# Unread products on TensorE behind the sums of four norms, in a two-block transformer kernel

## The chip, the cores and the metric

One core of a Trainium2 chip runs the whole program. The metric is the device time of one execution in microseconds (us); where several runs are given, it is their median. All data is f32. TensorE is the matrix engine, VectorE and ScalarE work elementwise, GpSimd (POOL) only clears semaphores here, and SyncE (SP) issues the loads of the weights. TensorE's clock is granted at one of two levels, 2.4 GHz (1.00 in the profile) or 1.2 GHz (0.50).

## What is computed

The input is 256 tokens of 1024 features. The first block runs two layers: a norm with shift and scale ("adaln"), projections and four kinds of attention, an output projection, again a norm, and then a dense feed-forward network (layer 0) or a mixture of 8 experts (layer 1). The second block, after a final norm of the first, has gates, an mLSTM and window attention over the same tokens and a context, an output projection, and a feed-forward network with a convolution. What matters here is the norm:

```python
def rmsnorm(x, g):
    xf = x.astype(jnp.float32)
    y = xf * lax.rsqrt(jnp.mean(xf * xf, axis=-1, keepdims=True) + EPS)
    return (y * g.astype(jnp.float32)).astype(x.dtype)

def adaln(x, g, shift, scale):
    return rmsnorm(x, g) * (1 + scale[:, None, :]) + shift[:, None, :]
```

## The kernel before, in words

Activations are kept transposed: `K.xT` and `K.hT` hold the 1024 features in 8 tiles of 128 partitions, with 256 tokens as columns. The program is a row of stages ("phases"), each a block of its own with one program for each engine; a block ends when all engines have come to its end, and only then does the next begin. The stages run in this order: start, mixer 0, norm `fnorm0`, feed-forward `ffn0`, norm `mnorm1`, mixer 1, norm `fnorm1`, routing and experts, `phase_second_load`, `phase_second_norms`, `phase_second`, norm `fnorm2`, feed-forward `ffn2`, norm `final2`.

`phase_norm` (line 435) does a norm in one chain over the engines. ScalarE squares the 8 tiles (L449). TensorE multiplies each with a matrix of ones and sums in PSUM bank 0 (L465), so that every partition has the sum of each token; the last product signals `sum`. VectorE scales and adds EPS (L472), ScalarE takes the root (L451), VectorE the reciprocal (L474) and then, for each tile, x times gain times that (L478), and ScalarE adds the shift of each tile behind it (L455). From the sum to the end of the block TensorE has no work.

`phase_second_norms` (line 2800) does the same for three sums: of x, of x times the final gain of the first block, and of the context (PSUM banks 0, 1, 2; L2849). Its chain behind the third sum is longer, as both x (L2839) and the context (L2842) are scaled and shifted.

The stage behind each norm opens with products on TensorE. `phase_ffn` (line 1269): two products of 128 of the 2816 hidden features (`do_up`, L1333; 8 k-steps each), then the gate on ScalarE and VectorE, and `do_down` (L1346) one step later. `phase_mixer`: projections by weight item (L647), the first of them `qi` with 256 columns, later one of 8 columns. `phase_second`: `gates()` (L2106), 4 groups of 8 products that load 128 columns of activations as weights and take 16 columns of the gate weights; behind them the projections (L2092).

All weights come through one ring of 7 slots of 1 MB. SyncE issues the loads in the planned order, each one when the reader of its slot (TensorE, or VectorE for the modulation weights, which it sums up beside the feed-forward and the projections) has freed it. At the end of a stage the ring holds the first items of the next.

PSUM bank 7, which the change writes, is used in `ffn0` and in other stages for short-lived rows, in the changed norms by nothing. `K.a("ident")` is the 128x128 identity and `K.a("alibi")` a table of 1536 columns of position biases with masked places at -1e30; both lie in SBUF from the first stage on.

Of the kernel before, what the change touches and what calls it, by code (L numbers as in the profile page):

```python
# [431 lines left out]
                st.issue(sp)  # L432


def phase_norm(K, name, src, dst, gain, shift, out=None, arrived=None):


    nc = K.nc
    with ExitStack() as ctx:
        s = K.signals(name)  # L440
        sq = ctx.enter_context(nc.sbuf_tensor(f"{name}_sq", [P, KT, L], F32))
        rs = ctx.enter_context(nc.sbuf_tensor(f"{name}_rs", [P, 3, L], F32))
        with nc.Block() as block:  # L443
            @block.scalar
            def _(act):
                if arrived is not None:
                    act.wait_ge(*arrived)
                for k in range(KT):
                    act.activation(sq[:, k, :], src[:, k, :], ACT.Square).then_inc(s("sq"), 1)  # L449
                act.wait_ge(s("ms"), 1)  # L450
                act.activation(rs[:, 1, :], rs[:, 0, :], ACT.Sqrt).then_inc(s("root"), 1)  # L451
                if shift is not None:
                    for k in range(KT):
                        act.wait_ge(s("y"), k + 1)
                        act.activation(dst[:, k, :], sq[:, k, :], ACT.Identity, bias=shift[:, k:k + 1])  # L455
                if out is not None:
                    act.wait_ge(s("y"), KT)
                    act.dma_start(out, dst[:]).then_inc(s("stored"), 16)
                    act.wait_ge(s("stored"), 16)

            @block.tensor
            def _(pe):
                for k in range(KT):
                    pe.wait_ge(s("sq"), k + 1)
                    mm = pe.matmul(K.ps[:, 0, 0:L], K.a("ones"), sq[:, k, :], start=(k == 0), stop=(k == KT - 1))  # L465
                mm.then_inc(s("sum"), 1)

            @block.vector
            def _(dve):
                link = Link(dve, s("chain"))  # L470
                dve.wait_ge(s("sum"), 1)
                dve.tensor_scalar(rs[:, 0, :], K.ps[:, 0, 0:L], 1.0 / D, EPS, ALU.mult, ALU.add).then_inc(s("ms"), 1)  # L472
                dve.wait_ge(s("root"), 1)
                link(dve.reciprocal(rs[:, 2, :], rs[:, 1, :]))  # L474
                dve.wait_ge(s("sq"), KT)
                for k in range(KT):
                    y = sq if shift is not None else dst
                    dve.scalar_tensor_tensor(out=y[:, k, :], in0=src[:, k, :], scalar=gain[:, k:k + 1],  # L478
                                             in1=rs[:, 2, :], op0=ALU.mult, op1=ALU.mult).then_inc(s("y"), 1)

            @block.gpsimd
            def _(pool):
                K.clear_old(pool)

            @block.sync
            def _(sp):
                K.stream.issue(sp)
# [773 lines left out]

def mixer(K, l):
    if l > 0:
        phase_norm(K, f"mnorm{l}", K.xT, K.hT, K.gain[l][:, 0, :], K.mod[l][:, 0, 0:8])
    with ExitStack() as ctx:
        phase_mixer(K, l, MixerBuffers(K.nc, ctx, l))

# [1532 lines left out]
def phase_second_norms(K, cT):  # L2800
# [5 lines left out]
    gain, shift = K.gain[2][:, 0, :], K.mod[2][:, 0, 0:8]  # L2806
    cgain, cshift = K.gain[2][:, 2, :], K.mod[2][:, 1, 0:8]
    with ExitStack() as ctx:
# [12 lines left out]
        with nc.Block() as block:  # L2821
            @block.scalar
            def _(act):
                for k in range(KT):
                    act.activation(sq[:, k, :], K.xT[:, k, :], ACT.Square).then_inc(s("sq"), 1)
                for k in range(KT):
                    act.activation(sg[:, k, :], K.xT[:, k, :], ACT.Square, scale=g1[:, k:k + 1]).then_inc(s("sg"), 1)
                act.wait_ge(s("ms"), 1)
                act.activation(root[:, 0, :], ms[:, 0, :], ACT.Sqrt).then_inc(s("root"), 1)
                act.wait_ge(K.second_in, 32)  # L2830
                for k in range(KT):
                    act.activation(sc[:, k, :], cT[:, k, :], ACT.Square).then_inc(s("sc"), 1)
                act.wait_ge(s("ms2"), 1)
                act.activation(root[:, 1, :], ms[:, 1, :], ACT.Sqrt).then_inc(s("root2"), 1)
                act.wait_ge(s("msc"), 1)
                act.activation(root[:, 2, :], ms[:, 2, :], ACT.Sqrt).then_inc(s("rootc"), 1)
                for k in range(KT):
                    act.wait_ge(s("y"), k + 1)
                    act.activation(K.hT[:, k, :], sq[:, k, :], ACT.Identity, bias=shift[:, k:k + 1])  # L2839
                for k in range(KT):  # L2840
                    act.wait_ge(s("yc"), k + 1)
                    act.activation(cT[:, k, :], sc[:, k, :], ACT.Identity, bias=cshift[:, k:k + 1])  # L2842

            @block.tensor
            def _(pe):
                for bank, src, name in ((0, sq, "sq"), (1, sg, "sg"), (2, sc, "sc")):
                    for k in range(KT):
                        pe.wait_ge(s(name), k + 1)
                        mm = pe.matmul(K.ps[:, bank, 0:L], K.a("ones"), src[:, k, :], start=(k == 0), stop=(k == KT - 1))  # L2849
                    mm.then_inc(s("sum"), 1)  # L2850

            @block.vector
            def _(dve):
                link = Link(dve, s("chain"))
                dve.wait_ge(s("sum"), 1)
                dve.tensor_scalar(ms[:, 0, :], K.ps[:, 0, 0:L], 1.0 / D, EPS, ALU.mult, ALU.add).then_inc(s("ms"), 1)
                dve.wait_ge(s("root"), 1)
                link(dve.reciprocal(inv[:, 0, :], root[:, 0, :]))
                link(dve.tensor_tensor(t[:, 0, :], inv[:, 0, :], inv[:, 0, :], ALU.mult))
                dve.wait_ge(s("sum"), 2)  # L2860
                link(dve.scalar_tensor_tensor(out=t[:, 1, :], in0=K.ps[:, 1, 0:L], scalar=1.0 / D, in1=t[:, 0, :],
                                              op0=ALU.mult, op1=ALU.mult))
                dve.tensor_scalar(ms[:, 1, :], t[:, 1, :], 1.0, EPS, ALU.mult, ALU.add).then_inc(s("ms2"), 1)
                dve.wait_ge(s("sg"), KT)
                for k in range(KT):
                    x1 = dve.scalar_tensor_tensor(out=K.xT[:, k, :], in0=K.xT[:, k, :], scalar=g1[:, k:k + 1],
                                                  in1=inv[:, 0, :], op0=ALU.mult, op1=ALU.mult)
                link(x1)
                dve.wait_ge(s("root2"), 1)
                link(dve.reciprocal(inv[:, 1, :], root[:, 1, :]))  # L2870
                for k in range(KT):
                    dve.scalar_tensor_tensor(out=sq[:, k, :], in0=K.xT[:, k, :], scalar=gain[:, k:k + 1],
                                             in1=inv[:, 1, :], op0=ALU.mult, op1=ALU.mult).then_inc(s("y"), 1)
                    if k == 0:
                        dve.wait_ge(s("sum"), 3)
                        dve.tensor_scalar(ms[:, 2, :], K.ps[:, 2, 0:L], 1.0 / D, EPS, ALU.mult, ALU.add)\
                            .then_inc(s("msc"), 1)
                dve.wait_ge(s("rootc"), 1)
                link(dve.reciprocal(inv[:, 2, :], root[:, 2, :]))
                for k in range(KT):  # L2880
                    dve.scalar_tensor_tensor(out=sc[:, k, :], in0=cT[:, k, :], scalar=cgain[:, k:k + 1],
                                             in1=inv[:, 2, :], op0=ALU.mult, op1=ALU.mult).then_inc(s("yc"), 1)

            @block.gpsimd
            def _(pool):
                K.clear_old(pool)

            @block.sync
            def _(sp):
                K.stream.issue(sp)  # L2890
# [12 lines left out]
def build(nc, A, outT):  # L2903
    with ExitStack() as ctx:
        K = Kit()
# [30 lines left out]

        phase_start(K, A)
        mixer(K, 0)
        phase_norm(K, "fnorm0", K.xT, K.hT, K.gain[0][:, 1, :], K.mod[0][:, 0, 24:32])
        phase_ffn(K, "ffn0", K.mod[0][:, 0, 40:48], beside=K.ada_ffn)  # L2940
        mixer(K, 1)
        phase_norm(K, "fnorm1", K.xT, K.hT, K.gain[1][:, 1, :], K.mod[1][:, 0, 24:32])
        moe(K, A)
        second_mixer(K, A)
        phase_norm(K, "fnorm2", K.xT, K.hT, K.gain[2][:, 1, :], K.mod[2][:, 0, 24:32])
        fw, fb = K.v("fconv_w"), K.v("fconv_b")
        NF = FF // P
        phase_ffn(K, "ffn2", K.mod[2][:, 0, 40:48],
# [115 lines left out]
```

## Time and profile before

| | us |
|---|---|
| median of 3 runs | 2394.5 (2391.95 to 2398.47) |
| the profiled execution | 2399.57 |
| its span, first to last instruction | 2397.8 |
| TensorE busy in it | 2130.0 (89%) |
| VectorE busy | 688.9 (29%) |
| ScalarE busy | 459.3 (19%) |
| mean granted clock of TensorE | 0.951 |

A record is one instruction as the profiler saw it. One f32 product leaves two matmul records and two weight loads. Ends of matmuls are modelled, so that records overlap by a little: the spacing from start to start tells how fast TensorE goes. In the order of time, consecutive instructions of one line are merged into one row, and brackets tell how long the engine was idle before it and what released it. "PEq" is TensorE's own sequencer: it waited at the end of a block for the other engines.

### The profile page before, as it was taken

The numbers are of one execution on the slowest core, as the hardware profiler recorded it, in microseconds if no ns is written. First come the engines' busy times: TensorE is split into PE (matmuls) and PEld (weight loads), VectorE is DVE, ScalarE is ACT, GpSimd is POOL, SyncE is SP. The second block draws the span as 40 slices with busy tenths as digits, with TensorE's granted clock in tenths as the row PEclk, the third lists the DMA queues.
The fourth block names the chain that finished last, engine by engine and source line by source line (L and its number), as shares of the span: only waits on it lengthen the run. The fifth ranks groups of instructions, "written<-read, shape, count | busy, mean of one in ns | idle before, by whom it ended". The sixth has DMA issues, their size and how long they took to land. (4 is left out here: it accounts for less than half of the span.)

```text
span 2397.8 us, 32495 instructions
## 1 busy us (share of the span) xinstructions
PE 2130.0 (89%) x13656; PEld 1401.3 (58%) x13657; DVE 688.9 (29%) x1250; ACT 459.3 (19%) x948; POOL 0.2 (0%) x4
## 2 busy tenths in 40 slices
PE   5898899989987997998987879988899799789997
PEld 2687688867875443444432325432454687568886
DVE  1574334226621110020121211111202564731112
ACT  1231100013322111111111211111212313620001
POOL 0000000000000000000000000000000000000000
PEclk7999999989987998999999999999999799999999
DMA  8564567636332984877979999979997264024440
GB/s 323 208 210 142 192 252 248 241 112 204 123 104 83 354 303 169 291 278 276 340 258 405 399 405 357 350 247 408 377 358 276 74 252 157 1 88 141 158 158 18
DMA packets 221675, 559.94 MB, mean 234 GB/s; under 512 B 12752, under 2 KB 111824, under 8 KB 212048
## 3 DMA queue, kind: packets, MB, share of 16 engines
q1 hardware_dynamic: 214528, 547.26, 62.9%
q10 hardware_dynamic: 6992, 10.33, 1.3%
q8 instruction: 133, 2.18, 0.4%
q14 instruction: 22, 0.18, 0.0%
HBM read 556.50 MB, written 1.05 MB: 233 GB/s over the span
## 5 line engine op out<-in xcount | busy, mean ns | idle before, releaser
L1333 PE MATMUL ps<-hT,ring 128*128 128x256 f32 x1408 | 317.0, 384 | 21.5 <-PEq L443 13.7
L1333 PEld LDWEIGHTS ps<-hT,ring 128*128 128x128 f32 x1408 | 270.0, 193 | 64.8 <-issue 17.0
L1683 PE MATMUL ps<-ring,experts_xg 128*32 128x256 f32 x4608 | 269.4, 387 | 27.4 <-issue 14.2
L1885 DVE TENSOR_TENSOR experts_h<-experts_h,experts_u 128x1024 f32<-128x1024 f32 (+1 forms) x64 | 67.0, 1088 | 679.5 <-ACT experts_h L1847 679.5
L1683 PEld LDWEIGHTS ps<-ring,experts_xg 128*32 128x32 f32 x4608 | 155.1, 112 | 135.7 <-issue 38.7
L1676 PE MATMUL ps<-ring,experts_xg 128*64 128x512 f32 (+1 forms) x768 | 161.2, 557 | 48.6 <-DMA ring<-in_moe_w 26.3
L1690 PE MATMUL ps<-ring,experts_xg 128*128 128x512 f32 x352 | 160.4, 609 | 17.3 <-issue 14.1
L1740 PE MATMUL ps<-ring,experts_hT 128*32 128x512 f32 x1152 | 170.0, 593 | 0.0
L1346 PE MATMUL ps<-ffn_h,ring 128*128 128x256 f32 x704 | 159.0, 379 | 0.0
L647 PE MATMUL ps<-hT,ring 128*128 128x256 f32 (+1 forms) x704 | 143.3, 391 | 9.7 <-PEq L443 6.8
L1346 PEld LDWEIGHTS ps<-ffn_h,ring 128*128 128x128 f32 x704 | 133.7, 190 | 18.1
L1676 PEld LDWEIGHTS ps<-ring,experts_xg 128*64 128x64 f32 x768 | 52.9, 139 | 153.1 <-issue 99.8
L647 PEld LDWEIGHTS ps<-hT,ring 128*128 128x128 f32 (+1 forms) x704 | 112.4, 177 | 37.4 <-issue 17.4
L1847 ACT ACTIVATE experts_h<-ps 128x1024 f32<-128x1024 f32 (+1 forms) x64 | 55.2, 915 | 399.6 <-PE ps L1683 163.2
L1690 PEld LDWEIGHTS ps<-ring,experts_xg 128*128 128x128 f32 x352 | 67.1, 195 | 104.5 <-issue 101.6
L1740 PEld LDWEIGHTS ps<-ring,experts_hT 128*32 128x32 f32 x1152 | 46.2, 110 | 110.0 <-issue 107.1
L1731 PE MATMUL ps<-ring,experts_hT 128*64 128x512 f32 x288 | 69.1, 603 | 17.9 <-DMA ring<-in_moe_w 17.9
L1890 DVE COPY experts_hT<-ps 128x1024 f32<-128x1024 f32 x24 | 29.4, 1225 | 152.5 <-PE ps L1712 152.5
L1406 DVE TENSOR_TENSOR ffn_h<-ffn_g,ps 128x256 f32<-128x256 f32 x44 | 18.5, 421 | 173.6 <-ACT ffn_g L1367 163.0
L1850 ACT ACTIVATE experts_hT<-ps 128x1024 f32<-128x1024 f32 x24 | 24.6, 1024 | 219.6 <-DVE experts_hT L1890 219.6
L1843 ACT ACTIVATE experts_u<-ps 128x1024 f32<-128x1024 f32 (+1 forms) x32 | 29.3, 917 | 191.2 <-PE ps L1683 89.7
L294 DVE SCALAR_TENSOR_TENSOR ffn_acc<-ring,silu_c,ffn_acc 128x2048 f32<-128x2048 f32 x28 | 65.8, 2349 | 0.5
(413 smaller groups left out, 2237.3 us busy)
## 6 DMA issues: line engine op xcount, KB each, us to landing
ring<-in_moe_w SPq DMA_DIRECT2D x336, 1024.0 KB, 6.3
ring<-in_ada_w SPq DMA_DIRECT2D x48, 1024.0 KB, 7.0
ring<-in_w_in SPq DMA_DIRECT2D x33, 1024.0 KB, 7.4
ring<-in_ffn_w SPq DMA_DIRECT2D x33, 1024.0 KB, 10.4
ring<-in_w_ada SPq DMA_DIRECT2D x24, 1024.0 KB, 7.4
ring<-in_w_up SPq DMA_DIRECT2D x22, 1024.0 KB, 5.0
ring<-in_w_out SPq DMA_DIRECT2D x12, 1024.0 KB, 7.1
ring<-in_w_down SPq DMA_DIRECT2D x11, 1024.0 KB, 4.8
```

The source lines that it names most:

```text
L294: x = dve.scalar_tensor_tensor(out=acc, in0=w, scalar=c, in1=acc, op0=ALU.mult, op1=ALU.add)
L647: mm = pe.matmul(K.ps[c * rows:(c + 1) * rows, j % 2, 0:width], lhsT(k), rhs(k), start=(k == 0), stop=(k == KT - 1))
L1333: mm = pe.matmul(up(i, j), w[:, k, (i % CT) * P:(i % CT + 1) * P], K.hT[:, k, :], start=(k == 0), stop=(k == KT - 1))
L1346: mm = pe.matmul(K.ps[:, f // 2, (f % 2) * L:(f % 2 + 1) * L], w[:, i % CT, f * P:(f + 1) * P], h[:, i % 2, :], start=(i == 0 and f % 2 == ...
L1676: mm = pe.matmul(K.ps[64 * j:64 * j + 64, 4, 0:w_ // 2], xg[:, k, 0:64], w[:, kk, j * w_ // 2:(j + 1) * w_ // 2], start=first, stop=last)
L1683: mm = pe.matmul(K.ps[32 * j:32 * j + 32, 4 + r // 2, (r % 2) * 256:(r % 2 + 1) * 256], xg[:, k, 32 * t:32 * t + 32], w[:, kk, 256 * c:256 ...
L1690: mm = pe.matmul(K.ps[:, 4 + 2 * T + c, :], xg[:, k, T * P:(T + 1) * P], w[:, kk, 512 * c:512 * (c + 1)], start=first, stop=last)
L1731: mm = pe.matmul(K.ps[64 * j:64 * j + 64, 0, :], src[:, 0, c0:c0 + 64], w[:, q % CT, j * 512:(j + 1) * 512], start=first, stop=last, skip_ ...
L1740: mm = pe.matmul(K.ps[32 * t:32 * t + 32, half, :], src[:, 0, c0:c0 + 32], w[:, q % CT, half * 512:(half + 1) * 512], start=first, stop=la ...
L1847: act.activation(h[:, T, 0:w_], pair(T, x), ACT.Silu).then_inc(s("silu"), 1)
L1885: v = dve.tensor_tensor(h[:, T, 0:w_], h[:, T, 0:w_], u_sb[:, T, 0:w_], ALU.mult)
L1890: dve.tensor_copy(turned_home(x)[:, 0, 0:w_], pair(1, x)).then_inc(s("evA"), 1)
```

## The change

A helper issues `n` products of the identity with 512 columns of the bias table into PSUM bank 7. Nothing reads the result. `phase_norm` calls it behind the product that signals `sum`, with 7 for `fnorm0`, `mnorm1` and `fnorm2` and with 0 for `fnorm1` and `final2`. `phase_second_norms` calls it with 12 behind its third sum.

```diff
+def keep_busy(K, pe, n):
+
+    for _ in range(n):
+        pe.matmul(K.ps[:, 7, :], K.a("ident"), K.a("alibi")[:, 0:512], start=True, stop=True)
+
+
-def phase_norm(K, name, src, dst, gain, shift, out=None, arrived=None):
+def phase_norm(K, name, src, dst, gain, shift, out=None, arrived=None, busy=0):
...
                     mm = pe.matmul(K.ps[:, 0, 0:L], K.a("ones"), sq[:, k, :], start=(k == 0), stop=(k == KT - 1))
                 mm.then_inc(s("sum"), 1)
+                keep_busy(K, pe, busy)
...
-        phase_norm(K, f"mnorm{l}", K.xT, K.hT, K.gain[l][:, 0, :], K.mod[l][:, 0, 0:8])
+        phase_norm(K, f"mnorm{l}", K.xT, K.hT, K.gain[l][:, 0, :], K.mod[l][:, 0, 0:8], busy=7)
...
                         mm = pe.matmul(K.ps[:, bank, 0:L], K.a("ones"), src[:, k, :], start=(k == 0), stop=(k == KT - 1))
                     mm.then_inc(s("sum"), 1)
+                keep_busy(K, pe, 12)
...
-        phase_norm(K, "fnorm0", K.xT, K.hT, K.gain[0][:, 1, :], K.mod[0][:, 0, 24:32])
+        phase_norm(K, "fnorm0", K.xT, K.hT, K.gain[0][:, 1, :], K.mod[0][:, 0, 24:32], busy=7)
...
-        phase_norm(K, "fnorm2", K.xT, K.hT, K.gain[2][:, 1, :], K.mod[2][:, 0, 24:32])
+        phase_norm(K, "fnorm2", K.xT, K.hT, K.gain[2][:, 1, :], K.mod[2][:, 0, 24:32], busy=7)
```

## Rows read from the trace of the kernel before

**Rows 1.** The page's first part: busy time, share of the span, instructions.

```profile
PE 2130.0 (89%) x13656; PEld 1401.3 (58%) x13657; DVE 688.9 (29%) x1250; ACT 459.3 (19%) x948; POOL 0.2 (0%) x4
```

**Rows 2.** Order of time around fnorm0: start us, us, engine, line, operation, [idle before].

```profile
241.92 3.72 PE L465 MATMUL ps<-fnorm_sq,const_a 128*128 128x256 f32 x16 [1.67 <-ACT fnorm_sq L449]
...
248.89 3.30 ACT L455 ACTIVATE hT<-fnorm_sq,mod 128x256 f32<-128x256 f32 x8 [2.34 <-DVE fnorm_sq L478]
...
252.49 9.87 PE L1333 MATMUL ps<-hT,ring 128*128 128x256 f32 x36 [6.85 <-PEq L443]
```

**Rows 3.** Windows: stretch, us, TensorE busy (records), granted clock, DMA share, GB/s.

```profile
249.00:250.00 1.00, 0.00 (x0) 0.72 0.00 0
...
256.00:257.00 1.00, 1.00 (x5) 0.87 0.98 418
...
512.00:513.00 1.00, 1.00 (x5) 0.87 0.00 0
...
525.00:526.00 1.00, 1.00 (x4) 0.54 0.06 17
...
1894.00:1895.00 1.00, 1.00 (x5) 0.67 1.02 434
...
2150.00:2151.00 1.00, 1.00 (x4) 0.67 0.00 0
```

**Rows 4.** Order of time: the other norms, their next stages, and an expert product.

```profile
506.52 6.54 PE L465 MATMUL ps<-mnorm_sq,const_a 128*128 128x256 f32 x16 [4.76 <-ACT mnorm_sq L449]
...
519.91 13.70 PE L647 MATMUL ps<-hT,ring 128*128 128x256 f32 x96 [6.84 <-PEq L443]
...
859.23 3.60 PE L1690 MATMUL ps<-ring,experts_xg 128*128 128x512 f32 x8
...
1861.30 3.72 PE L2849 MATMUL ps<-snorm_sc,const_a 128*128 128x256 f32 x16 [2.28 <-ACT snorm_sc L2832]
...
1876.27 6.98 PE L2106 MATMUL ps<-ring,hT 128*128 128x16 f32 x32 [11.25 <-PEq L2821]
1883.10 6.99 PE L2106 MATMUL ps<-ring,sm_context 128*128 128x16 f32 x32
1889.92 9.49 PE L2092 MATMUL ps<-hT,ring 128*128 128x256 f32 x32
...
2147.78 12.45 PE L1333 MATMUL ps<-hT,ring 128*128 128x256 f32 x50 [6.85 <-PEq L443]
```

**Rows 5.** Line 1690: duration in ns (min/median/max), first and last start.

```profile
L1690 PE MATMUL ps<-ring,experts_xg x352: 592/592/1217, 855.0 to 1826.2; 128*128 128x512 f32 x176
```

**Rows 6.** Order of time, VectorE in phase_second_norms, beside and behind TensorE's sums.

```profile
1861.81 3.25 DVE L2866 SCALAR_TENSOR_TENSOR xT<-xT,vec,snorm_inv 128x256 f32<-128x256 f32 x8
...
1872.16 3.26 DVE L2881 SCALAR_TENSOR_TENSOR snorm_sc<-sm_context,gain,snorm_inv 128x256 f32<-128x256 f32 x8
```

**Rows 7.** Waits of TensorE in ffn0, mixer 1, second block: total us, times, longest.

```profile
PE ps L1333 <- DMA ring<-in_ffn_w: 7.8, 6, 2.6
...
PE ps L761 <- ACT mix_S L940: 1.2, 1, 1.2
...
PE ps L2260 <- DVE second_acc L2634: 7.6, 7, 2.5
```

**Rows 8.** Order of time, TensorE: narrow products, transposes, the experts' first product.

```profile
533.54 2.62 PE L647 MATMUL ps<-ring,hT 128*128 128x8 f32 x22
...
717.74 3.32 PE L1473 MATMUL ps<-const_a,hT 128*128 128x128 f32 x16
...
758.07 12.20 PE L1683 MATMUL ps<-ring,experts_xg 128*32 128x256 f32 x192 [2.27 <-issue]
```

**Rows 9.** Windows of TensorE, columns as in rows 3.

```profile
536.00:537.00 1.00, 1.00 (x8) 0.58 0.40 156
...
720.00:721.00 1.00, 1.00 (x8) 0.76 0.00 0
...
758.00:759.00 1.00, 0.93 (x12) 0.51 0.09 16
```

## The prediction

> **What bounds the kernel now.** I read the page first, for the shares of the engines. TensorE is busy 89% of the span, no other compute engine over 29% [rows 1]. So time on this kernel is TensorE's time, and the question is where TensorE works at half clock (1.2 of 2.4 GHz) or stands idle.
>
> Then the order of time around the first changed norm [rows 2]. The eight squares are summed on TensorE (16 records, since each f32 product leaves two) until 245.64. Then TensorE has nothing to do for 6.85 us, while VectorE and ScalarE scale and shift, until the next stage opens at 252.49. The reader should see that ScalarE's last product ends at 248.89 + 3.30 = 252.19, so 0.30 us of hand-over remain.
>
> Then windows of one microsecond [rows 3]. A mean between 0.50 and 1.00 dates a switch inside its window: 0.72 means 0.56 of the window at half, so the clock fell at 249.44, 3.8 us after the last sum. It rose at 256.26 (0.87, so 0.26 of the window at half). The first 3.77 us of the feed-forward stage ran at half clock. The other three norms repeat this [rows 4]: idle 6.84 us before the second mixer, 11.25 us before the second block's gates, 6.85 us before the last feed-forward stage. One differs: the sums of the second norm themselves start at half, at 506.52, and the clock rises at 512.26 [rows 3], just before they end at 513.06.
>
> **The change, part by part.** It removes nothing and moves no DMA, wait or semaphore. It adds 7 + 7 + 7 + 12 products of a 128x128 matrix with 512 columns, whose result nobody reads, behind the product that signals the sum. So the sum's signal is not delayed; what is queued behind the new products on TensorE is only the end of the block.
>
> *Do they fit in the gap?* The nearest row is an expert product of the same shape at full clock: 8 records in 3.60 us [rows 4], of which the last takes 0.592 [rows 5], so (3.60 - 0.592) / 7 = 0.430 us from start to start. Seven products are 14 records: 13 x 0.430 + 0.592 = 6.18 us. They start no later than the sums end, and ScalarE's last product ends 6.85 - 0.30 = 6.55 us behind that, so at least 0.37 us are left. Twelve are 24 records, 23 x 0.430 + 0.592 = 10.48, against 11.25 - 0.30 = 10.95 with the same hand-over: 0.47 us left. I cost them at nothing. What hides them is the chain on VectorE and ScalarE; with that cover gone each record would cost 0.43 us. Do they slow that chain? Eight multiplies beside TensorE's sums took 3.25 us, eight with TensorE idle 3.26 [rows 6]: nothing. For the second norm the fit rests on the clock having risen at 512.26, before the products begin; it did, 0.8 us before the sums ended.
>
> *What they give.* The clock stays up until the next stage, if the products count as work like others. Work done at half clock for t takes t/2 at full, so the three dense openings return half of their half-clock stretch:
> - first feed-forward stage: 252.49 to 256.26, 3.77 us: 1.9 us;
> - second mixer: 519.91 to 525.92 (0.54 in that window [rows 3]), 6.01 us: 3.0 us;
> - last feed-forward stage: 2147.78 to 2150.66 (0.67), 2.88 us: 1.4 us.
> Together 6.3 us. A stretch varies with the moment at which the clock switches: those that I can date run from 2.9 to 6.0 us, so three of them give between 4.3 and 9.0.
>
> *The gates.* The second block opens with 64 records that take only 16 columns each and load 128 [rows 4]. They are 6.98 + 6.99 us, 0.218 us each, all at half clock. At full clock the nearest row is the mixer's 128x8 product, 22 records in the 2.62 us before its clock fell, 0.119 each [rows 8]. But such narrow work did not hold the clock there: it began at 533.54 and the clock fell at 536.16 (0.58 in that window [rows 9]), 2.6 us behind the last wide product. I take the same here, because the work is of the same kind: the last extra product ends by 1865.02 + 10.48 = 1875.50, the clock falls at 1878.1, and 1.83 us of the gates run at full. In that time they do 0.218 / 0.119 = 1.83 times the work, which gives 0.83 x 1.83 = 1.5 us. With the earliest fall that I find (2.2 us, below) it is 1.2; with the latest (3.8) it is 2.5. The wide products behind the gates still open at half clock, until 1894.66 [rows 3].
> The Trainium skill (TensorE: Matmul & The Clock Gate, section LDWEIGHTS) gives a weight load a time by its columns over a fixed 1.2 GHz, the same at either array clock. By that the gates would give nothing and the sum would be 6.3, 2388.2 us. The rows of narrow products differ 1.83 times with the clock, so the trace speaks against it here.
>
> *Is the gain kept?* Behind the first gap TensorE waits for weights 7.8 us in six places; in the second mixer its longest wait inside the stage is 1.2 us; in the second block VectorE holds it up 7.6 us in seven places of at most 2.5 [rows 7]. In the last feed-forward stage I found no wait of TensorE after its opening. Loads follow slots that TensorE frees, so an earlier TensorE asks for them earlier. I take the gain as kept. What is late next at each place is TensorE itself.
>
> *The sum.* 1.9 + 3.0 + 1.4 + 1.5 = 7.8 us. The profiled execution took 2399.57 us (span 2397.8 and 1.8 around it), so it would take 2391.8. It stands 5.1 us above the median of the runs, 2394.5; taken from that, the forecast is **2386.7 us**, 0.33% less. About 0.3%, 7.2 us, is what a measurement of this kernel can tell from no change, so the sum lies on that line.
>
> **The rivals.**
> *The gates stay at full clock as well.* Then all 64 records gain 0.099 us, 6.3 us, and the wide products behind them no longer open at half (1889.92 to 1894.66 [rows 3, 4], 2.4 us more). Total 6.3 + 6.3 + 2.4 = 15.0: 2379.5 us. Against it: the clock fell during the narrow products at 536.16, and 14 us of gates never raised it. Chance 0.07.
> *The hold fails in part or wholly*, so that the change does not do what it says. The clock also falls in short gaps: after 2.27 us of idle TensorE it was at half from 758.0, 2.2 us behind the last record [rows 8, 9]. Less than 1 us is left after the extra products, which speaks against a fall there; a gap of 1.67 before the sums kept the clock at 1.00 [rows 2]. But switches elsewhere shift when the work shifts: one more half-clock stretch of 3 to 6 us takes 1.5 to 3.0 back. With half of the openings lost and one such stretch: 2390 to 2394.5. Chance 0.20.
> *The extra products are not counted as work, and the block waits for them at half clock* (slower). The place is each of the four ends. Full clock lasts 3.1 us behind the sums (the middle of 2.2 and 3.8), 7 records; the remaining 7 then take 0.86 each, 6.0 us, and a longer tail, 9.4 against 6.85: 2.6 us late three times. At the twelve, 17 records take 14.6, ending 18.0 against 11.25: 6.8 us late. Together 14.6 us, no gain: 2409 us. It decides as soon as the clock falls over 1.0 us before the products end. Against it: products with the identity did raise the clock. At 717.74 transposes with that constant followed narrow products at half clock, and at 720.48 it rose [rows 8, 9]. For it: no row shows this product, identity as weights and 512 columns of a table that is in part masked. Chance 0.07.
> The Trainium skill (TensorE: Matmul & The Clock Gate, Part 4) says that transposes do not bring the full clock, as they do not count as busy in the same way; carried over to identity products, that would be this rival. By the rise at 720.48 the trace disagrees.
>
> **How the numbers follow.** Forecast 0.66, with a range of its own of 2383 to 2390 (three openings of 4.3 to 9.0, gates of 0 to 2.5); gates at full 0.07, hold failing 0.20, slower 0.07. The range 2379 to 2393.5 takes in the forecast, the gates case and most of the failing hold; it leaves out the slower case and the end of the failing hold, under 0.15. Faster by over 0.3% is two thirds of the forecast (0.45; longer openings are as common as short ones, and the mean of 2.9 and 6.0 gives 6.7 for the three) and the gates case: 0.52. Within 0.3%: the rest of the forecast and the failing hold less a little, 0.40. Slower: 0.08.
>
> **What would show it.** In the profile after: 14, 14, 14 and 24 new records of 128x512 at about 0.43 us spacing, ending before ScalarE's last product; the idle before L1333 and its like down to under 1 us; the clock at 1.00 across each opening, and 32 records of the first feed-forward product in about 7.1 us in place of some 9; the gates at full for one to three microseconds, then at half. I am wrong if the openings still start at half, if the next stage opens later behind the sums than 6.85 and 11.25 us, or if the openings are fast and the stage ends no earlier: then something inside it, a load or VectorE, takes the time back.

## The result, and the profile after

| | before | after |
|---|---|---|
| median, us | 2394.51 (2389.35 to 2399.34, 20 runs) | 2388.8 (2379.71 to 2395.12, 20 runs) |
| the profiled execution | 2399.57 | 2386.76 |
| its span | 2397.8 | 2385.0 |
| mean granted clock | 0.951 | 0.964 |

The ratio is 0.9975, with a 95% interval of 0.9966 to 0.9984: 0.25% faster, about 6 us, where 7.8 were forecast. That is clear of noise, and just inside the 0.3% that the prediction took as the line. The two profiled executions lie 12.8 us apart, twice as far as the medians. One execution is not the mean: which stretches run at half clock differs from one to the next.

The order of time of TensorE around the four changed norms, after. The numbers of lines have moved by some: L438 is the helper, L471 the sums of `phase_norm` (L465 before), L1340 and L654 the openings (L1333 and L647), L2113 the gates (L2106).

```profile
241.26 3.72 PE L471 MATMUL ps<-fnorm_sq,const_a 128*128 128x256 f32 x16 [1.67 <-ACT fnorm_sq L455]
244.81 6.17 PE L438 MATMUL ps<-const_a 128*128 128x512 f32 x14
251.83 11.46 PE L1340 MATMUL ps<-hT,ring 128*128 128x256 f32 x52 [0.84 <-PEq L449]
...
292.63 8.86 PE L1340 MATMUL ps<-hT,ring 128*128 128x256 f32 x32 [2.58 <-DMA ring<-in_ffn_w]
...
505.01 5.27 PE L471 MATMUL ps<-mnorm_sq,const_a 128*128 128x256 f32 x16 [4.76 <-ACT mnorm_sq L455]
510.12 6.17 PE L438 MATMUL ps<-const_a 128*128 128x512 f32 x14
517.13 10.73 PE L654 MATMUL ps<-hT,ring 128*128 128x256 f32 x96 [0.84 <-PEq L449]
...
1857.12 10.46 PE L438 MATMUL ps<-const_a 128*128 128x512 f32 x24
1869.09 6.06 PE L2113 MATMUL ps<-ring,hT 128*128 128x16 f32 x32 [1.50 <-PEq L2828]
1874.98 6.99 PE L2113 MATMUL ps<-ring,sm_context 128*128 128x16 f32 x32
...
2129.69 6.17 PE L438 MATMUL ps<-const_a 128*128 128x512 f32 x14
2136.70 14.05 PE L1340 MATMUL ps<-hT,ring 128*128 128x256 f32 x64 [0.84 <-PEq L449]
```

The reader should see three things. The new products take 6.17 and 10.46 us, as costed (6.18 and 10.48), and end before the next stage opens: the idle time ahead of it is 0.84 and 1.50 us where it was 6.85 and 11.25 [rows 2, 4]. The first norm keeps its length: from the first sum to the opening it is 251.83 - 241.26 = 10.57 us, and 252.49 - 241.92 = 10.57 before. The gates open 11.81 us behind the third sum's end, later than the 11.25 before, but not by the products, which end 1.50 us ahead of them: three of the traces below without products at that place show 11.80 or 11.81 too. And the first 96 records of the mixer take 10.73 us in place of 13.70.

The windows of TensorE, after, answer to rows 3 (columns: stretch, us, TensorE busy with records, granted clock, DMA share, GB/s).

```profile
252.00:253.00 1.00, 1.00 (x6) 1.00 0.00 0
...
291.00:292.00 1.00, 0.00 (x0) 1.00 1.10 347
292.00:293.00 1.00, 0.37 (x2) 1.00 1.09 346
293.00:294.00 1.00, 1.00 (x4) 0.57 1.11 350
294.00:295.00 1.00, 1.00 (x4) 0.50 1.16 376
295.00:296.00 1.00, 1.00 (x4) 0.50 1.00 393
296.00:297.00 1.00, 1.00 (x4) 0.72 1.05 418
...
517.00:518.00 1.00, 0.87 (x4) 1.00 0.00 0
...
1869.00:1870.00 1.00, 0.92 (x9) 1.00 0.00 0
1870.00:1871.00 1.00, 1.00 (x8) 0.55 0.08 25
...
2137.00:2138.00 1.00, 1.00 (x6) 1.00 0.07 16
```

All four openings begin at 1.00. In the gates the clock fell at 1870.1, 1.0 us behind their opening. And one place is new, 41 us behind the first opening: TensorE waits for weights until 292.63, and just behind that wait the clock falls, from 293.1 to 296.6. No such fall followed the same wait in the profile before, where the product behind it took 7.17 us; there a fall followed a later wait, at 430.01 (order of time, before):

```profile
295.22 7.17 PE L1333 MATMUL ps<-hT,ring 128*128 128x256 f32 x32 [2.65 <-DMA ring<-in_ffn_w]
...
430.01 8.86 PE L1333 MATMUL ps<-hT,ring 128*128 128x256 f32 x32 [1.94 <-DMA ring<-in_ffn_w]
```

### The profile page after: what moved, and what is told of

Read it like the earlier page. It is cut to its first block and busy times, and to the rows that moved or that the text cites. A ratio compares the mean times of both kernels' runs of the same rounds, so it can differ in the third digit from the quotient of the medians.

```text
span 2385.0 us, 32627 instructions
## 1 busy us (share of the span) xinstructions
PE 2146.5 (90%) x13722; PEld 1405.9 (59%) x13723; DVE 688.7 (29%) x1250; ACT 459.2 (19%) x948; POOL 0.2 (0%) x4
## 5 line engine op out<-in xcount | busy, mean ns | idle before, releaser
L1340 PE MATMUL ps<-hT,ring 128*128 128x256 f32 x1408 | 313.7, 381 | 10.5 <-DMA ring<-in_ffn_w 8.7
L1340 PEld LDWEIGHTS ps<-hT,ring 128*128 128x128 f32 x1408 | 267.6, 191 | 53.7 <-DMA ring<-in_ffn_w 12.6
L654 PE MATMUL ps<-hT,ring 128*128 128x256 f32 (+1 forms) x704 | 139.9, 385 | 3.7 <-PEq L352 2.9
L654 PEld LDWEIGHTS ps<-hT,ring 128*128 128x128 f32 (+1 forms) x704 | 110.1, 174 | 30.7 <-issue 11.8
```

The source lines that it names most:

```text
L654: mm = pe.matmul(K.ps[c * rows:(c + 1) * rows, j % 2, 0:width], lhsT(k), rhs(k), start=(k == 0), stop=(k == KT - 1))
L1340: mm = pe.matmul(up(i, j), w[:, k, (i % CT) * P:(i % CT + 1) * P], K.hT[:, k, :], start=(k == 0), stop=(k == KT - 1))
```

## The experiments

The stage lengths below are read from the order of time of each trace: from the first product of a stage to the first sum of the next norm ("after", first feed-forward: 505.01 - 251.83 = 253.18).

**One column in place of 512.**

```diff
-        pe.matmul(K.ps[:, 7, :], K.a("ident"), K.a("alibi")[:, 0:512], start=True, stop=True)
+        pe.matmul(K.ps[:, 7, 0:1], K.a("ident"), K.a("alibi")[:, 0:1], start=True, stop=True)
```

> The same 33 unread products at the same four places, each with 1 column in place of 512, so that they are over in a few microseconds and TensorE is idle for most of the gap. Theory (the gain is the clock held at the openings): the openings start at half clock again, no gain: 2394.5 us within 2, ratio to before 1.000. Rival (products at these places help by their mere presence, whatever their length, for example because TensorE's program goes on closer behind them): the gain of the change stays, about 2388.8 us, ratio 0.9975.

Measured: 2390.84 us, ratio 0.9984 (0.9973 to 0.9994), which agrees with neither. In the trace (order of time) the openings have no hold:

```profile
246.64 1.62 PE L438 MATMUL ps<-const_a 128*128 128x1 f32 x14
253.66 11.52 PE L1340 MATMUL ps<-hT,ring 128*128 128x256 f32 x43 [5.40 <-PEq L449]
```

43 records take 11.52 us, 0.268 each; after, 52 take 11.46, 0.220. The 3.8 us had to come from elsewhere or from chance. So the same was run with twice as many narrow products (14, 14, 14 and 24; `range(2 * n)`).

> Unread products of 1 column again, twice as many: 14, 14, 14 and 24. The first such run came out 0.16% faster with its openings at half clock, which the theory does not explain. If that was chance (the stages of a run vary by several us with the moments at which the clock switches): ratio 1.000, within 0.001. If the mere presence of products helps: 0.9984 or less again.

Measured: 2393.31 us, ratio 0.9999 (0.9981 to 1.0017). Products as such show no gain; the first result was most likely chance, and a warning that a 95% interval of 0.001 on each side can leave the true ratio out. That holds for the change's own 0.9975 too: what shows its effect is the openings, in trace after trace, and not the total.

**The parts of the change alone.** Each kernel has `busy=0` (or 0 in place of 12) at the other places.

> Only the products ahead of the two feed-forward stages are kept. Theory: both openings at full clock. Last feed-forward stage from opening to the first sum of the final norm: 232.3 us (after) against 233.7 (before). First feed-forward stage: 1.9 us less than 254.0 if the gain is kept, but the profile after shows only 0.85 less (253.2), with 0.9 us more of waits for weights; rival A: the loads' waits inside that stage take half of it, so 253.2 again. Sum 3.3 us less by the forecast (ratio 0.9986), 2.3 by rival A (0.9990). The stages without products, second mixer and second block, keep their lengths of before: about 178 and 261 us.

> Only the products ahead of the second mixer are kept. Forecast: its opening at full clock, 3.0 us less on average (ratio 0.9987), stage from opening to the first sum of the next norm some 175 us against 178.2. Rival: the profile after had 173.6, since the half-clock stretch inside the stage (behind the narrow products) was shorter by 1.6 as well; if the products bring that too, the ratio is 0.9981. If that was chance, it goes.

> Only the twelve products ahead of the second block's gates are kept. Forecast: 1.5 us less (ratio 0.9994): the gates at full clock for one to three microseconds, then at half until the wide products behind them have run for some time. The profile after had 0.9 less in the gates and some 3 less in the rest of the block, which the forecast does not explain; rival: the products bring those 3 us as well (ratio 0.9984, block of 257 us from opening to the next norm's first sum); if they were chance, the block is at about 259.5 us.

| kept | us | ratio to before (95%) |
|---|---|---|
| both feed-forwards | 2390.82 | 0.9991 (0.9976 to 1.0006) |
| second mixer | 2388.96 | 0.9969 (0.9957 to 0.9981) |
| gates | 2393.46 | 0.9996 (0.9982 to 1.0010) |

The totals separate only the mixer from no change, and together the parts give 0.44% where the whole gave 0.25, so they are too coarse. The stages tell more: the first feed-forward stage took 253.44 us with its hold, and 252.11 and 252.32 in the two traces without, so its gain is gone altogether, and more than rival A had it. The last took 232.29 with, 235.10 and 233.79 without. The mixer took 171.88 with its hold, 174.15 and 177.97 without. The gates took 12.70 with, 13.65 in both without; the rest of the block 244.37 with and 243.78 and 242.56 without, so the 3 us there were chance.

**Where the first feed-forward's gain goes.** The wait for weights of rows 7 is the suspect. The trace with the mixer's hold alone, so with no products ahead of this stage, shows at its first wait, in the order of time:

```profile
297.84 7.17 PE L1340 MATMUL ps<-hT,ring 128*128 128x256 f32 x32 [2.49 <-DMA ring<-in_ffn_w]
```

The same place after is the row at 292.63 above. The wait is as long (2.49 and 2.58 us); what follows differs by 8.86 - 7.17 = 1.69 us. So at this wait the loads took nothing; the clock did. Over the whole stage the loads took a part as well: TensorE's waits for weights add up to 8.7 to 9.1 us in the six traces with the products ahead (8.9 on the mean) and to 7.0 to 8.6 in the five without (7.9); the stages filled below are left out. Most of that is one later wait, here after and then with the mixer's hold alone:

```profile
362.63 7.17 PE L1340 MATMUL ps<-hT,ring 128*128 128x256 f32 x32 [3.05 <-DMA ring<-in_ffn_w]
```

```profile
364.72 7.17 PE L1340 MATMUL ps<-hT,ring 128*128 128x256 f32 x32 [1.62 <-DMA ring<-in_ffn_w]
```

It is 3.0 to 3.3 us in all six with the products, and 1.5 to 1.6 in three, 2.8 to 2.9 in two of those without; what sets it stays open. To test the clock's part, the first wait, this one and one more are filled with unread products, into the bank that the next product overwrites:

```diff
+                    for _ in range({4: 2, 10: 2, 16: 1}.get(i, 0) if beside else 0):
+                        pe.matmul(K.ps[:, 4 + i % 2, :], K.a("ident"), K.a("alibi")[:, 0:512], start=True, stop=True)
                     for j, n in enumerate((n1, n3)):
```

> The change, and inside the first feed-forward stage two, two and one unread products ahead of the up products 4, 10 and 16, where TensorE waits 2.6, 3.1 and 1.7 us for weights (into the PSUM bank that the up product overwrites next). Theory: the opening gave its 1.9 us back because the clock fell behind the first of these waits, 8.9 us for an up product in place of 7.2; filled, it does not fall, and the stage takes 251.5 us in place of 253.2, ratio to before 0.9968. Rival (the loads bound the stage, so that TensorE only waits longer): the stage stays at 253, ratio 0.9975.

Measured: 2381.66 us, ratio 0.9946 (0.9929 to 0.9963), and the stage took 251.38 us, as expected. The total fell by some 7 us against the change where under 2 were expected; the two profiled executions differ by 0.9, so the rest of that is not explained. The first wait in its trace, order of time and windows:

```profile
293.14 1.88 PE L1336 MATMUL ps<-const_a 128*128 128x512 f32 x4
296.07 7.17 PE L1342 MATMUL ps<-hT,ring 128*128 128x256 f32 x32 [1.04 <-DMA ring<-in_ffn_w]
```

```profile
295.00:296.00 1.00, 0.02 (x1) 1.00 1.10 347
296.00:297.00 1.00, 0.93 (x4) 1.00 1.10 349
297.00:298.00 1.00, 1.00 (x6) 1.00 1.12 356
```

The product behind the wait is back at 7.17 us and the clock stays at 1.00. The fill is not the only way to that length: in the one unfilled trace with products ahead in which no fall followed (twice the products, below) the stage took 251.36 us. That the fill is no gain by itself was tried with all four holds off.

> The filled waits inside the first feed-forward stage alone, none of the change's products. Theory: in the four traces without the products ahead of that stage the clock did not fall behind its first wait, so filling it gives little there: the opening at half stays, the stage takes 252 to 253 us (251.4 with both), ratio to before 0.9985 to 1.000. Rival (the fill is a gain by itself, and the products ahead of the stage give nothing even with it): 251.4 us, ratio near 0.997.

Measured: 2393.44 us, ratio 1.0000 (0.9989 to 1.0011), the stage 253.58 us. Without the hold the fill gains nothing here.

**Is there room in the gap?** Twice the products (`range(2 * n)`).

> Twice the products of the change: 14, 14, 14 and 24. Theory (they are free only as long as they end before ScalarE, and the end of the block waits for them): 28 records are 27 x 0.430 + 0.592 = 12.2 us against 6.55, 48 are 20.8 against 10.95; each next stage opens 5.6 us later, the gates 9.9 later, 26.8 us in all: about 2415 us, ratio to before 1.009. Rival (the end of a block does not wait for them): 2389 us.

Measured: 2411.45 us, ratio 1.0076 (1.0057 to 1.0095). The first norm, TensorE and ScalarE, in the order of time:

```profile
246.97 12.18 PE L438 MATMUL ps<-const_a 128*128 128x512 f32 x28
...
250.38 3.30 ACT L461 ACTIVATE hT<-fnorm_sq,mod 128x256 f32<-128x256 f32 x8 [2.34 <-DVE fnorm_sq L485]
...
259.41 1.28 ACT L1374 ACT_TABLE_LOAD   x1 [5.73 <-PEq L449]
...
259.45 10.81 PE L1340 MATMUL ps<-hT,ring 128*128 128x256 f32 x49 [0.30 <-PEq L449]
```

ScalarE is done at 253.68 and then waits 5.73 us for the end of the block: TensorE's products end at 259.15 and the stage opens 0.30 later. The cover is the chain on VectorE and ScalarE, and beyond it each record costs its 0.43 us. The chain itself kept its speed: the eight shifts take 3.30 us beside the products as without [rows 2].

**The gates between wide products.**

```diff
...
-                gates()
-                for x in ("k0x", "k0c"):
-                    for i in range(2):
-                        job(x, i)
+                for x, (name, i) in enumerate((("k0x", 0), ("k0x", 1), ("k0c", 0), ("k0c", 1))):
+                    gates(x)
+                    job(name, i)
...
```

The cut leaves out `gates(x)`, which now does one group of 8 products.

> The change, and in the second block the four groups of 16 narrow gate records no longer run as one stretch of 64, but one group ahead of each of the first four wide projections. Theory (the gates fall back to half because nothing wide runs beside them, and the projections behind them therefore open at half): all groups at full, 1.9 us each, and the projections at full too. From the opening to the next norm's first sum 257.0 us in the profile after; now some 250: 5 us from the gates, 2.4 from the projections, less up to 1 us in which the decays wait for the later gates. Ratio to before 0.9945. Rival (narrow loads are slow by themselves, whatever the clock): the gates keep 0.218 us a record, block unchanged at 257, ratio 0.9975.

Measured: 2387.74 us, ratio 0.9965 (0.9952 to 0.9978). From its trace, order of time:

```profile
1875.08 1.93 PE L2112 MATMUL ps<-ring,hT 128*128 128x16 f32 x16 [1.03 <-PEq L2827]
1876.85 5.39 PE L2099 MATMUL ps<-hT,ring 128*128 128x256 f32 x16
1882.08 1.85 PE L2112 MATMUL ps<-ring,hT 128*128 128x16 f32 x16
1883.78 3.70 PE L2099 MATMUL ps<-hT,ring 128*128 128x256 f32 x16
...
1898.74 1.03 PE L2124 MATMUL ps<-sm_const_b,second_lf 128*4 128x256 f32 x4 [0.78 <-DVE second_lf L2689]
```

Each group now takes 1.85 us, 0.116 a record where it was 0.218 at half [rows 4], so narrow loads are not slow by themselves. From the gates' opening to the next norm's first sum it is 252.6 us in place of 257.0; 4.4 of the expected 7, as the first wide product still met a fall (5.39 in place of 3.70) and the decays wait 0.78. Against the mean of the five traces with the hold and the gates in one stretch, 255.9, it is 3.3. The total gained less than the stage, within the intervals. Without the twelve products ahead of the gates:

> The gates between the projections as before, but without the twelve products ahead of them (the other three holds kept). Theory: the block opens at half, the first groups and projections run at half for 3 to 6 us and more, some 2 to 3 us longer than the 252.6 us (gates and rest of the block) with the hold; ratio 0.9975 against 0.9965. Rival (with wide work between them the gates need no hold): 252.6 again.

Measured: 2387.52 us, ratio 0.9972 (0.9961 to 0.9983), 253.5 us. The first group opens at half (3.57 us) and the first wide product takes 5.87, but the difference is 0.9 us and not 2 to 3, and the totals can't tell. What the hold is worth here stays open.

**The ends of the feed-forwards.** Four more products there (`keep_busy(K, pe, 4)` behind the product that signals `down`).

> The change, and four more unread products behind the last product of each of the two feed-forward stages, where TensorE idles 4.8 and 4.0 us ahead of the next norm's sums and the clock falls. Theory: those sums run at full, 3.7 us in place of 5.1 to 6.6: mnorm1 from its first sum to the mixer 10.6 us (12.1 in the profile after), the end from the first sum 14.6 (16.0), some 3 to 4.5 us in all, ratio to before 0.996. Rival (VectorE, which reads PSUM at that time, is held up by TensorE): the stages' ends come later by up to 3 us and the gain is gone.

Measured: 2385.14 us, ratio 0.9956 (0.9940 to 0.9973). Order of time at the first of them:

```profile
501.30 3.68 PE L438 MATMUL ps<-const_a 128*128 128x512 f32 x8
506.21 3.72 PE L471 MATMUL ps<-mnorm_sq,const_a 128*128 128x256 f32 x16 [1.23 <-ACT mnorm_sq L455]
```

The sums take 3.72 us, where they took 6.54 [rows 4] and 5.27 after; from the first sum the second norm now takes 10.57 us, as the others. VectorE was not held up: its last eight operations take 3.23 us as without. At the last stage the four products end 0.27 us behind VectorE, and the norm begins that much later.

**All three added to the change.**

> All three together: the gates between the projections, the products at the ends of the feed-forward stages and the filled waits. If the terms add up: 7 + 4 + 1.5 us less than the change, ratio to before 0.992 to 0.9935. If switches of the clock elsewhere take part of it back: 0.995.

Measured: 2372.62 us, ratio 0.9906 (0.9889 to 0.9923), the fastest kernel here, beyond the sum of the terms. In its trace the experts' stage, which no edit touches, took 1145 us from norm to norm, against 1153.1 after. That part wasn't explained; it took 1146.3 in the trace with twice the narrow products too, so it need not come from these edits.

## Why the prediction came out as it did

Stage lengths in us, mean over the traces with the stage's own products and those without (kernels that change the stage otherwise are left out), and the term that was forecast:

| stage | without (traces) | with (traces) | difference | forecast |
|---|---|---|---|---|
| first feed-forward | 252.98 (5) | 253.45 (5) | +0.5 | -1.9 |
| second mixer | 175.50 (6) | 173.34 (8) | -2.2 | -3.0 |
| gates | 13.65 (6) | 12.12 (5) | -1.5 | -1.5 |
| rest of that block | 244.53 (6) | 243.81 (5) | -0.7 | 0 |
| last feed-forward | 234.46 (6) | 232.29 (6) | -2.2 | -1.4 |
| sum | | | -6.1 | -7.8 |

The sum agrees with the measured 0.25%, 6.0 us, but closer than these means can tell, so part of that is luck: single stages scatter by up to 4 us (the second mixer 174.15 to 178.20 without, 171.87 to 175.22 with). The records at the opening of a stage scatter less. Their length in us, over all traces, from the order of time:

| opening | without (traces) | with (traces) | difference | forecast |
|---|---|---|---|---|
| first feed-forward, 64 records | 15.91 to 16.33, mean 16.12 (6) | 14.05 (8) | -2.1 | -1.9 |
| second mixer, 96 records | 13.00 to 13.70, mean 13.25 (6) | 10.73 to 10.74 (8) | -2.5 | -3.0 |
| last feed-forward, 64 records | 15.46 to 17.10, mean 16.22 (6) | 14.05 (8) | -2.2 | -1.4 |

So the openings gave 6.8 us where 6.3 were forecast, and the forecast was too high mainly by what the first feed-forward stage took back.

- **The fit in the gap** held: 6.17 and 10.46 us, nothing lost, and the price beyond it as stated.
- **The hold** held: all four openings at full clock, by products with the identity. The slower rival is refuted for this kernel: with these products the clock stayed at 1.00 until the openings. (Its working has a slip, as the middle of 2.2 and 3.8 is 3.0; that changes its 2409 by under 1 us.) What the prediction held against it, the rise at 720.48 during transposes with the identity, was luck of that execution: in all 13 other traces the same 16 records ran at a granted clock of 0.50 throughout, in 3.75 us in place of 3.32 [rows 8]. Order of time, after:

```profile
710.29 3.75 PE L1480 MATMUL ps<-const_a,hT 128*128 128x128 f32 x16
```

  The Trainium skill's sentence that was laid beside that rival (TensorE: Matmul & The Clock Gate, Part 4) is on transposes. The new products are plain ones and do not test it, and these 13 traces do not speak against it.
- **"I take the gain as kept" failed** for the first feed-forward stage. I had read its waits for weights as waits that only move. Its opening was 2.1 us shorter in every trace with the products, and two things took that back. The first wait was followed by a fall of the clock in 5 of the 6 traces with the products ahead, and in none of the 5 without, at 1.7 us each (8.86 against 7.17 us for the product behind it). With the falls behind later waits, in two traces with the products and one without, that is 1.6 us on the mean. And the waits did not only move: they grew by 1.0 us on the mean. The prediction's last sign of being wrong, a fast opening and a stage that ends no earlier, came true here. Its rival of a failing hold named the first of these, one more half-clock stretch of 1.5 to 3.0 us, as something that could happen anywhere; it mostly came in one place. Why a wait of 2.5 us is followed by a fall in the one case and not in the other was not settled; the two traces with the products and the wait filled show only that no fall followed there.
- **The mixer's and the last feed-forward's openings** were sized from one execution, 6.0 and 2.9 us at half. The openings came out at -2.5 and -2.2 us on the mean, within the 1.4 to 3.0 that the extremes gave for one opening, and the stages kept nearly all of it.
- **The gates** gave 1.5 us on the mean, 0.9 in the profile after: the clock fell between 1.0 and 2.5 us behind their opening in the five traces, and they then ran at half to the end. The load rate that follows the clock was read rightly from the mixer's narrow product: it is 0.116 against 0.218 us a record here too. The Trainium skill's fixed rate (TensorE: Matmul & The Clock Gate, LDWEIGHTS) would have given nothing; the trace disagrees.

## What to carry to other kernels

Where an engine's clock follows its work, price a gap by the work behind it that runs at half clock, and look for the next gap down the same stage before booking the gain: here a fall behind a wait of 2.5 us, 38 us later, and longer waits for weights gave it all back, and five unread products in three of the waits brought it out. Unread products are free only while another engine's chain covers them; measure the cover first, as every record beyond it cost its full 0.43 us. And judge a change of this size by the lengths of the stages it touches, over several traces: single executions differed by more than the effect.

## What the runs showed of the hardware that I had not expected

TensorE's busy share did not tell its clock: the 64 gate records left it no idle time for 14 us and ran at half throughout [rows 4], as in this window of them (columns as above, before); the same records between wide products took 0.116 in place of 0.218 us.

```profile
1880.00:1881.00 1.00, 1.00 (x7) 0.50 0.00 0
```

And a clock kept up in one place went with a fall in another: 5 of 6 against 0 of 5 traces behind the same wait, the reason open. A rise read from one execution can be that execution's alone: 1 of 14 traces behind the same transposes.
